# Routing gates put into a dense table: 256 indirect adding DMAs in the place of ones-and-zeros matmuls

### What is the reference?

```python
s1, i1 = lax.top_k(s[:, :, 0], PEER_TOPK)
s2, i2 = lax.top_k(s[:, :, 1], PEER_TOPK)
cand = s1[..., :, None] + s2[..., None, :]          # 16 x 16 pairs
top, sel = lax.top_k(cand.reshape(Tp, PEER_HEADS, 256), PEER_TOPK)
eidx = jnp.take_along_axis(cidx, sel, axis=-1)      # i1 * 128 + i2
gates = jax.nn.softmax(top, axis=-1)
act = jax.nn.gelu(jnp.einsum('td,ted->te', xb, eu[ib]))
out = jnp.einsum('te,ted->td', wb * act, ev[ib])
```

### What was edited?

The ones-and-zeros blocks and what feeds them are gone: the transposes of the choices, their splitting into bfloat16 parts, VectorE's ones and zeros, the matmuls, ScalarE's copies and stores. In their place ScalarE's queue clears the table in DRAM with 32 DMAs of zeros behind tiles 18 to 33. VectorE computes the cell of each gate from expert and token, and once both prompt tiles have their gates and the table is clear, GpSimd issues 256 indirect DMAs: each adds 128 gates (one of each token of a tile, 4 bytes each) to their cells. GpSimd waits for a head's adds of a token tile before the next head's adds of that tile are issued. GpSimd's program does this behind the pair indices of the third token tile. The table's layout becomes that of the gelus, and its load is contiguous in each partition.

```diff
-TCH = 16
-NCH = TD // TCH
-BT = 8
-NBT = TD // BT
+ZERO_AT = 18
 ROUTE_US = 3.7
...
+        cell = spare[:, 0:2 * P].bitcast(I32).rearrange("p (i s) -> p i s", s=P)
+        gate_of = spare[:, 2 * P:4 * P].rearrange("p (i s) -> p i s", s=P)
+        zeros = spare[:, 4 * P:4 * P + EG * TD // 2]
         ROUTEN = 2 * 2048 + 2 * TD + DC * T + 2 * EG * TD
-        gates_dram = nc.dram_tensor("gates_dense", (NCH, P, P, TCH), F, kind="Internal").ap()
+        gates_dram = nc.dram_tensor("gates_dense", (NG, P, EG, TD), F, kind="Internal").ap()
+        gate_cells = gates_dram.rearrange("g p k (t o) -> (g p k t) o", o=1)
...
+                if i == 0:
+                    nc.gpsimd.memset(zeros, 0.0).then_inc(zeros_ready, 1)
...
+            def scatter_gates(h):
+
+                for i in range(TT - 1):
+                    at_least(pool, scattered[i], 16 * TOPK * h)
+                    for s in range(TOPK * h, TOPK * (h + 1)):
+                        pool.indirect_dma_start(out=gate_cells,
+                                                out_offset=bass.IndirectOffsetOnAxis(ap=cell[:, i, s:s + 1], axis=0),
+                                                in_=gate_of[:, i, s:s + 1], in_offset=None, compute_op=ALU.add
+                                                ).then_inc(scattered[i], 16)
+
+            pool.wait_ge(sel_ready, TT - 1)
+            pool.wait_ge(zero_out, 16 * 2 * NG)
+            for h in range(HEADS):
+                scatter_gates(h)
...
+                if i < TT - 1:
+                    cells(i)
+                    yield 1.5
+
+            def cells(i):
+
+                group, where = bposf[:, :, :].rearrange("p h k -> p (h k)"), eidx[:, :, :].rearrange("p h k -> p (h k)")
+                e1, e2 = eint[:, :].bitcast(I32), eint2[:, :].bitcast(I32)
+                if i == 0:
+                    link(V.tensor_tensor(sel[:, 2, :], ident[:, :], iota[:, :], ALU.mult))
+                    link(V.reduce_sum(token[:, 0:1], sel[:, 2, :], axis=AX.X))
+                    ch.done(V.tensor_scalar(token[:, 1:2], token[:, 0:1], float(P), None, ALU.add))
+                ch.wait()
+                dve.wait_ge(cidx_used, i + 1)
+                link(V.tensor_scalar(e2, e1, 3, None, ALU.logical_shift_right))
+                ch.done(V.tensor_copy(group, e2))
+                link(V.tensor_scalar(where, sel[:, 0, :], float(EG * TD), token[:, i:i + 1], ALU.mult, ALU.add))
+                link(V.scalar_tensor_tensor(out=where, in0=sel[:, 1, :], scalar=float(TD), in1=where, op0=ALU.mult, op1=ALU.add))
+                link(V.scalar_tensor_tensor(out=where, in0=group, scalar=float((P - 1) * EG * TD), in1=where, op0=ALU.mult, op1=ALU.add))
+                link(V.tensor_copy(cell[:, i], where))
...
-                V.tensor_tensor(sel[0:r, 2, 0:H * TOPK].rearrange("p (h k) -> p h k", k=TOPK), best[0:r, 0:H],
+                out = gate_of[:, i, :] if i < TT - 1 else sel[0:r, 2, 0:H * TOPK]
+                V.tensor_tensor(out.rearrange("p (h k) -> p h k", k=TOPK), best[0:r, 0:H],
...
-            def onehots(i):
-                s = i % 4
-
-                def col(j):
-                    return idT[:, j, BT * i:BT * i + BT].unsqueeze(2).to_broadcast([P, BT, P])
-                at_least(dve, gmm, 2 * (i - 3))
-                ch.done(V.tensor_tensor(one1[:, s], wide, col(0), ALU.is_equal))
-                hot = one2[:, s, 2 * BT:3 * BT]
-                link(V.tensor_tensor(hot, wide, col(1), ALU.is_equal))
-                for j in range(3):
-                    n = V.tensor_tensor(one2[:, s, j * BT:(j + 1) * BT], hot,
-                                        parts[:, j, BT * i:BT * i + BT].unsqueeze(2).to_broadcast([P, BT, P]), ALU.mult)
-                    if j < 2:
-                        ch.done(n)
-                n.then_inc(onehots_ready, 1)
-                made["ones", i] = now[0]
...
-                V.tensor_tensor(prod[:, k % 2, :].rearrange("p (c t) -> p c t", t=TCH), src[:, k, :].rearrange("p (c t) -> p c t", t=TCH),
-                                gates_of_group(g)[:, :, k * TCH:(k + 1) * TCH], ALU.mult).then_inc(prod_done, 1)
+                V.tensor_tensor(prod[:, k % 2, :], src[:, k, :], gates_of_group(g)[:, k, :], ALU.mult).then_inc(prod_done, 1)
...
-            def gate_rows(i):
-
-                c, h = i // 2 % 2, i % 2
-                if h == 0:
-                    at_least(act, stage_out[c], i // 4 * 16)
-                for q in range(2):
-                    act.wait_ge(gmm, i * 2 + q + 1)
-                    t0 = 8 * h + 4 * q
-                    nc.scalar.activation(stage[:, c, :, t0:t0 + 4].rearrange("p n t -> p t n"),
-                                         bank(4 + 2 * h + q).rearrange("p (t n) -> p t n", n=P),
-                                         ACT.Copy).then_inc(gcopied, 1)
-                if h == 1:
-                    act.wait_ge(gcopied, i * 2 + 2)
-                    act.dma_start(gates_dram[i // 2], stage[:, c, :, :]).then_inc(stage_out[c], 16)
...
-                act.dma_start(gates_of_group(g), gates_dram.rearrange("c p (g k) t -> g p c (k t)", k=EG)[g]
-                              ).then_inc(gate_in[g % 2], 16)
+                act.dma_start(gates_of_group(g), gates_dram[g]).then_inc(gate_in[g % 2], 16)
+
+            def clear_gates(g):
+                if g == 0:
+                    act.wait_ge(zeros_ready, 1)
+                for h in range(2):
+                    act.dma_start(gates_dram[g, :, h * EG // 2:(h + 1) * EG // 2, :], zeros.rearrange("p (k t) -> p k t", t=TD)
+                                  ).then_inc(zero_out, 16)
...
-                for i in range(NBT):
-                    if n == made["ones", i] + 2:
-                        gate_rows(i)
+                if ZERO_AT <= n < ZERO_AT + NG:
+                    clear_gates(n - ZERO_AT)
                 if n == GATE0_AT - 3:
-                    for c in range(2):
-                        act.wait_ge(stage_out[c], 16 * (NCH // 2))
+                    for i in range(TT - 1):
+                        act.wait_ge(scattered[i], 16 * HEADS * TOPK)
                     act.wait_ge(gelu_out[0], 32)
...
-            def transposes(t):
-                pe.wait_ge(sel_ready, t + 1)
-                at_least(pe, idT_ready, t - 1)
-                for j in range(3):
-                    n = nc.tensor.transpose(bank(2 + t % 2, P, j * P), sel[:, j, :], ident[:, :])
-                n.then_inc(selT_done, 1)
...
-            def dense_gates(i):
-
-                pe.wait_ge(onehots_ready, i + 1)
-                for q in range(2):
-                    b = 2 * (i % 2) + q
-                    at_least(pe, gcopied, 2 * i + q - 3)
-                    for t in range(4):
-                        for j in range(3):
-                            n = mm(bank(4 + b, P, t * P), one1[:, i % 4, 4 * q + t, :], one2[:, i % 4, BT * j + 4 * q + t, :],
-                                   start=j == 0, stop=j == 2)
-                    n.then_inc(gmm, 1)
```

More of the change, by code:

```diff
@@ L328, in hybrid_step @@
         picked = [rows[:, 0:2048], rows[:, 2048:2 * 2048]]
-        gates0 = rows[:, 2048:2 * 2048].rearrange("p (c t) -> p c t", t=EG * TCH)
+        gates0 = rows[:, 2048:2 * 2048].rearrange("p (k t) -> p k t", t=TD)
         y_out = rows[:, 0:DC * T].rearrange("p (c t) -> p c t", t=T)
@@ L333, in hybrid_step @@
         gelq = tail[:, 0:DC * T].rearrange("p (k t) -> p k t", t=T)
+        spare = tail[:, DC * T:]
+        cell = spare[:, 0:2 * P].bitcast(I32).rearrange("p (i s) -> p i s", s=P)
+        gate_of = spare[:, 2 * P:4 * P].rearrange("p (i s) -> p i s", s=P)
+        zeros = spare[:, 4 * P:4 * P + EG * TD // 2]
         ROUTEN = 2 * 2048 + 2 * TD + DC * T + 2 * EG * TD
-        gates_dram = nc.dram_tensor("gates_dense", (NCH, P, P, TCH), F, kind="Internal").ap()
+        gates_dram = nc.dram_tensor("gates_dense", (NG, P, EG, TD), F, kind="Internal").ap()
+        gate_cells = gates_dram.rearrange("g p k (t o) -> (g p k t) o", o=1)
         ps = ctx.enter_context(nc.psum_tensor("ps", [P, 4096], F))
@@ L409, in hybrid_step @@
         gsum = view(carve(HEADS), HEADS)
-        idT_o = at[0]
         best = view(carve(P), HEADS, TOPK)
@@ L416, in hybrid_step @@
         eint2 = view(carve(P), P)
-        idT = view(idT_o, 3, TD)
-        assert at[0] <= ROUTEN and 3 * TD <= 6 * P
+        assert at[0] <= ROUTEN
         small = csil[:, :, :].rearrange("p k n -> p (k n)")
-        parts = small[:, 0:3 * TD // 2].bitcast(BF).rearrange("p (a b) -> p a b", b=TD)
-        picks = small[:, 3 * TD // 2:3 * TD // 2 + 4 * SLOTS].rearrange("p (a b) -> p a b", b=SLOTS)
+        picks = small[:, 0:4 * SLOTS].rearrange("p (a b) -> p a b", b=SLOTS)
         at_gelu, at_row = picks[:, 0].bitcast(I32), picks[:, 1].bitcast(I32)
@@ L424, in hybrid_step @@
         tok = soft[:, 0, 0:1]
+        token = soft[:, 1, 0:2]
         loose = keysT[0:NB * NS]
[L427 to L431, removed]
```

(8 more changed lines are left out.)

### What does the profiler show before the change?

How to read it: one execution, slowest core, us unless ns; L and a number is a source line. 1 busy time by engine, 2 the same in 40 slices (tenths; PEclk the granted TensorE clock), 3 DMA queues, 4 the chain that set the end, 5 groups by cost and what they waited for, 6 DMA issues and landing times.

```text
span 2212.8 us, 32288 instructions
## 1 busy us (share of the span) xinstructions
PE 2125.0 (96%) x13760; PEld 1864.9 (84%) x13760; DVE 1474.9 (67%) x1847; ACT 827.8 (37%) x757; POOL 441.7 (20%) x348
## 2 busy tenths in 40 slices
PE   5799999999999999999999999989999999999996
PEld 0387788878999999999999999978888888888885
DVE  3336785553578787899995333446777777777667
ACT  0131452342333334454554333424444433444333
POOL 0000000000000000000000000074667777776000
PEclk7899999999999999999999999999999999999998
DMA  9987667767445555565666556587898889988751
GB/s 399 390 346 298 266 269 308 308 233 283 148 161 190 180 192 193 175 229 213 213 226 216 193 177 228 186 275 238 283 308 303 291 286 305 310 293 288 229 173 65
DMA packets 168000, 545.94 MB, mean 247 GB/s; under 512 B 29744, under 2 KB 79280, under 8 KB 129200
## 3 DMA queue, kind: packets, MB, share of 16 engines
q1 hardware_dynamic: 82288, 432.71, 54.9%
q10 hardware_dynamic: 72112, 75.83, 10.1%
q0 software_dynamic: 13456, 35.32, 4.3%
HBM read 503.66 MB, written 39.89 MB: 246 GB/s over the span
## 4 chain that ended last, share of the span: by engine, by line
PE 90%; DMA 6%; DVE 2%; ACT 1%; ACTq 1%; issue 0%; SPq 0%; DVEq 0%
PE ps L1569 16%; PE ps L1570 16%; PE ps L1575 15%; PE ps L1854 10%; PE ps L1853 10%; PE ps L1862 10%; DMA raw<-in_w_stream_dram 4%; PE ps L1609 3%; PE ps L1801 2%; PE ps L1649 2%; DMA x<-in_w_stream_dram 2%; PE ps L1650 2%; PE ps L1656 2%; ACT w_hi L1297 1%; PE ps L1782 0%; DVE w_lo L677 0%
## 5 line engine op out<-in xcount | busy, mean ns | idle before, releaser
L677 DVE TENSOR_TENSOR w_lo<-raw,w_hi 128x2048 fp32r<-128x2048 f32 x308 | 704.9, 2289 | 408.3 <-ACT w_hi L1297 386.7
L1569 PE MATMUL ps<-act_hi,w_hi 128*128 128x288 f32 x2624 | 713.4, 298 | 1.0 <-ACT w_hi L1297 1.0
L1297 ACT ACTIVATE w_hi<-raw 128x2048 fp32r<-128x2048 f32 x308 | 588.2, 1910 | 326.9 <-DMA raw<-in_w_stream_dram 115.5
L1570 PE MATMUL ps<-act_lo,w_hi 128*128 128x288 f32 x2624 | 707.3, 297 | 0.0
L646 POOL DMA_INDIRECT rows<-in_w_stream_dram,csil x256 | 380.4, 1486 | 762.2 <-DVE gw_lo L1172 593.7
L1569 PEld LDWEIGHTS ps<-act_hi,w_hi 128*128 128x128 f32 x2624 | 494.4, 188 | 20.4 <-issue 20.1
L1570 PEld LDWEIGHTS ps<-act_lo,w_hi 128*128 128x128 f32 x2624 | 494.1, 188 | 0.3
L1853 PE MATMUL ps<-w_hi,gw_pl 128*128 128x512 f32 x1024 | 407.1, 398 | 9.5 <-ACT w_hi L1297 9.5
L1854 PE MATMUL ps<-w_hi,gw_lo 128*128 128x512 f32 x1024 | 405.9, 396 | 0.0
L1575 PE MATMUL ps<-act_hi,w_lo 128*128 128x288 f32 x2624 | 373.7, 295 | 0.0
L1575 PEld LDWEIGHTS ps<-act_hi,w_lo 128*128 128x128 f32 x2624 | 356.5, 188 | 0.1
(11 more groups left out here) (221 smaller groups left out, 1448.5 us busy)
## 6 DMA issues: line engine op xcount, KB each, us to landing
raw<-in_w_stream_dram SPq DMA_DIRECT2D x372, 1024.0 KB, 6.2
x<-in_w_stream_dram SPq DMA_DIRECT2D x32, 1024.0 KB, 8.3
gelus<-tail ACTq DMA_DIRECT2D x16, 1024.0 KB, 5.8
gates_dense<-mix ACTq DMA_DIRECT2D x16, 1024.0 KB, 7.7
act_lo<-gates_dense ACTq DMA_DIRECT2D x15, 1024.0 KB, 14.3
act_hi<-gelus ACTq DMA_DIRECT2D x15, 1024.0 KB, 17.4
mix<-in_w_stream_dram SPq DMA_DIRECT2D x4, 1024.0 KB, 8.8
rows<-in_w_stream_dram,csil POOLq DMA_INDIRECT x256, 6.7
```

The source lines that it names most:

```text
L677: V.tensor_tensor(w_lo[:, s, :], raw_of(u), w_hi[:, s, :].bitcast(F), ALU.subtract).then_inc(lo_ready, 1)
L1297: nc.scalar.activation(w_hi[:, s, :], raw_of(u), ACT.Copy).then_inc(hi_ready, 1)
L1569: mm(bank(b, T), w_hi[:, s, w], act_hi[:, c, :], start=c == 0, stop=False)
L1570: n = mm(bank(b, T), w_hi[:, s, w], act_lo[:, c, :], start=False, stop=False)
```

### How long did it take before?

| what | value |
| --- | --- |
| time, median of 3 runs | 2215.03 us (2213.55 to 2218.48) |
| time of the profiled execution | 2214.57 us |
| its span | 2212.8 us |
| TensorE matmuls, busy | 2125.0 us (96%), 13760 instructions |
| VectorE, busy | 1474.9 us (67%) |
| ScalarE, busy | 827.8 us (37%) |
| GpSimd, busy | 441.7 us (20%) |
| chain that ended last | TensorE 90%, DMA 6%, VectorE 2% |
| of it the ones-and-zeros matmuls (line 1801) | 2% |

### Faster or slower?

Slower: a run takes 1.0% more time than it did.

The changed kernel takes 2240.05 us, the median of 4 runs (2235.97 to 2242.86). The kernel before took 2216.76 us beside it, the median of 4 runs (2213.55 to 2219.01). The ratio is 1.010, with a 95% interval of 1.0086 to 1.0114: the change makes the kernel slower by 1.0%. The profiled execution took 2235.97 us, its span is 2234.2 us.

The account below looks back on a forecast made before the run. The prediction took TensorE as the bound, busy for 96% of the span; 37 x (7.84 - 6.39), about 54 us, would be saved and the adds, done in time, cost nothing, giving 2162 us, range 2152 to 2255 us.

Parts of the forecast that it names:

- the price of an adding DMA: On GpSimd: 256 adding DMAs cost as much as gathers, 1.62 or 1.77 us an issue, 415 or 454 us in all.
- The size of the window: GpSimd free at 847 us, ScalarE's request for group 0's gates near 1312 us: about 465 us, 1.82 us an add.
- The gain: First product on TensorE: 37 tiles fall from 7.84 to 6.39 us each without the ones-and-zeros blocks, about 54 us saved.
- The waits between heads: GpSimd's waits for a head's earlier adds should be hidden, because 16 issues of the other token tile lie between.
- strongest way to a slower kernel: Adds on GpSimd dearer than gathers, or landings delaying heads; at 3 us each, about 2465 us; chance of slower 0.29.

### Why was the prediction wrong in its direction, and where it was right?

**The main cause.** The kernel is slower because 256 adding DMAs last longer on GpSimd than the time that the program leaves them. They run from 855.6 to 1393.5 us, 538 us, and are needed at 1329.4 us. ScalarE stands 66.5 us there, and TensorE, which needs ScalarE's high parts of the weights, loses 65.4 us. That is more than the 50.2 us gained where the ones-and-zeros matmuls are gone. With half of the adds left out the wait is gone, and the kernel takes 2173.3 us in the place of 2240.1 (2217.7 before).

**The step that failed** is the price of an adding DMA. It was taken from the gathers of the kernel before, 1.62 or 1.77 us an issue with the gap. The time from GpSimd's being free to the request, 465 us, allowed 1.82 us each, and so it was concluded that the adds "end shortly before they are needed" and that nearly all of the 54 us gained would be kept: 2162 us. An adding issue takes 1.55 us undisturbed, a gather 0.95; with the gap of 0.30 us and the stretched issues that is 2.10 us in the mean. Plain indirect writes of the same 128 elements to the same cells take 0.97 us and 1.63 us in the mean, so that it is the adding that costs 0.58 us more, not the direction. 256 plain writes last 417.5 us, almost the 415 us that had been worked out for 256 adds, and with them the kernel takes 2176.7 us. With 2.10 us an add the forecast's own sum comes near the result: the adds end at 847 + 538 = 1385 us, 73 us behind the request at 1312 us, and 2215 - 54 + 73 is 2234 us. The measured time lies inside the range that was given, 2152 to 2255 us, by the width of the range: the forecast saw the adds as in time.

**The size of the window was nearly right, in part by luck.** 465 us were expected between the start of the adds and the request; it was 474 us (855.6 to 1329.4). The start came 9 us and the request 17 us later than expected. The clears, which had no term, held up both; with the clears on GpSimd the adds begin at 845.9 us. The request came later also because the tiles gained 50 us and not 54.

**The gain was right.** 54 us were expected from the tiles that had shared TensorE with the ones-and-zeros matmuls; 50 us are seen between tiles 38 and 113. With half of the adds left out and the clears on GpSimd, the kernel takes 2157.8 us against 2217.7 us before: 60 us less. Some 7 us of that come from the start of the second product, which had no term. Before, three of ScalarE's four issues of the loads there took 3.44, 3.69 and 8.51 us, and TensorE stood 9.5 us behind ScalarE's high parts; now the same three take 3.30, 1.01 and 0.46 us, and TensorE stands 2.1 us. The gate table's load has become contiguous in a partition, which fits, but it was not changed by itself. The timeline of ScalarE and the matmuls behind it (busy, mean ns | idle before) in the kernel before, and then in the changed one:

```profile
1457.36 3.44 ACTq L1490 DMA_DIRECT2D act_lo<-gates_dense  x1
1460.83 3.69 ACTq L1494 DMA_DIRECT2D act_hi<-gelus  x1
...
1465.44 8.51 ACTq L1494 DMA_DIRECT2D act_hi<-gelus  x1
...
L1853 PE MATMUL ps<-w_hi,gw_pl 128*128 128x512 f32 x1024 | 407.1, 398 | 9.5 <-ACT w_hi L1297 9.5
```

```profile
1485.84 3.30 ACTq L1463 DMA_DIRECT2D act_lo<-gates_dense  x1
1489.17 1.01 ACTq L1473 DMA_DIRECT2D act_hi<-gelus  x1
...
1493.40 0.46 ACTq L1473 DMA_DIRECT2D act_hi<-gelus  x1
...
L1806 PE MATMUL ps<-w_hi,gw_pl 128*128 128x512 f32 x1024 | 406.9, 397 | 2.1 <-ACT w_hi L1285 2.1
```

**A term was missing:** the clears. Their issues stand in ScalarE's program in front of the high part of the next tile, two of them held it for 5.22 us, and the tiles there lost 12.5 us. Issued by GpSimd, the same clears let these tiles run nearly as before (110.2 us for 17 tiles, 109.7 before). Alone that brings the kernel to 2223.9 us, since the adds are still waited for; with half of the adds left out as well it goes from 2173.3 to 2157.8 us. The Trainium skill, "DMA: Bandwidth & Descriptors", section "Rules for kernel authors", says that spreading DMAs over the issuing engines saves only the time of the issuing sequencer and gives no bandwidth. The traces agree: it was the issuing engine's time that came back, 12.0 us over these 17 tiles.

**The waits between heads were judged rightly.** They were expected to be hidden behind the other token tile's issues, and 0.30 us of issue is all that stands before any of the 256 adds. (In three other runs one such wait shows: 2.0 us with half of the adds, 2.1 us with the clears on GpSimd, 4.7 us with plain writes.) The forecast's strongest way to a slower kernel named the right mechanism, a dearer adding issue, but put it at 3 us; it was 2.10.

### What carries over to other kernels?

An engine off the critical path has a deadline, and the estimate of it needs the price of the very form of instruction that will run there: here the margin was 0.05 to 0.2 us an issue, and the price borrowed from another form was 0.3 to 0.5 us too low, 256 times. Before work is moved to an engine with slack, compare the end of that work with the first instruction that waits for it in an in-order program, and ask what else stands behind that wait; here it was the weights of TensorE. The same holds for a DMA issue: put it on an engine whose program feeds nobody at that moment.

### What did the runs show of the hardware?

- An indirect DMA of 128 elements of 4 bytes occupies GpSimd for 0.95 us as a gather, 0.97 us as a scattered write and 1.55 us as a scattered add, plus a gap of 0.30 us. The Trainium skill, "Perfetto Trace Analysis", section "DMA Instruction — SWDGE (GPSIMD)", says that the profiler ends such an instruction when its descriptors are generated, not when the data has moved. The trace agrees in so far as the end of the instruction is not the landing: the last add occupied GpSimd for 1.55 us, ScalarE, which waited for its landing, went on 3.1 us after its start, and the median from issue to landing was 3.8 us over the 256 adds.
- About one issue a tile is stretched, by 0.8 us in the mean among the adds (76 of 256, to 2.38 us) and by 1.3 us among the plain writes (67, to 2.26 us). It is the one during which VectorE's subtraction of that tile (2.29 us, two inputs in SBUF) ends, in 74 of the 76 adds and in none of the others. Each of the 74 ends 1.42 us behind the end of the subtraction, whether it took 1.90 or 3.36 us in all; 64 of the 67 stretched plain writes end 0.84 us behind it. So such an issue stands until the subtraction is done, and then has all but 0.13 us of its own 1.55 or 0.97 us left. While VectorE stood still, from 1329 to 1394 us, all issues took 1.55 to 1.57 us. Two issues and the two subtractions beside them, of the changed kernel:

```profile
1321.60 2.10 POOL L641 DMA_INDIRECT gates_dense<-tail  x1 [0.30 <-issue]
1325.86 2.66 POOL L641 DMA_INDIRECT gates_dense<-tail  x1 [0.30 <-issue]
...
1319.98 2.29 DVE L686 TENSOR_TENSOR w_lo<-raw,w_hi 128x2048 fp32r<-128x2048 f32 x1 [5.67 <-ACT w_hi L1285]
1324.81 2.29 DVE L686 TENSOR_TENSOR w_lo<-raw,w_hi 128x2048 fp32r<-128x2048 f32 x1 [2.53 <-ACT w_hi L1285]
```

The Trainium skill, "GPSIMD Engine Reference", section "1. Specifications", says that GpSimd shares its SBUF interfaces with VectorE, and names instructions with two SBUF inputs as a case of contention. The rows fit that; VectorE's part was read from the traces and not tried alone.
- In the changed kernel, while ScalarE waited for the adds, TensorE stood still from 1335.3 to 1398.0 us. Its granted clock, 1.00 (2.4 GHz) before, was 0.50 (1.2 GHz) from 1340 to 1394 us, still 0.50 from 1398 to 1401 us when TensorE worked again, and 1.00 from 1404 us on. The first matmuls began 0.24 us apart in the place of 0.13, and the second tile behind the wait took 9.42 us in the place of 6.39: the wait costs TensorE some 3 us beyond its own length.
- The clears are issued by GpSimd in 0.53 to 0.57 us each; on ScalarE's queue single issues took from 0.33 to 4.93 us, the two longest (4.73 and 4.93 us) directly behind two stores of gelus. Why they were long was not tried.
